# Order of VectorE's work inside each attention step: row maximum first, then the former unit's reciprocal, then low parts, with the queries' low parts last

**Profiler page.** One profiled execution on the slowest core, in us unless ns is written; L12 is line 12 of the kernel. 1 busy time (PEld: TensorE's weight loads), 2 busy tenths in 40 slices (PEclk: granted clock), 3 DMA queues, 4 the chain that ended last, 5 costly groups with the idle time before them and its releaser, 6 DMA issues.

```text
span 3088.2 us, 52132 instructions
## 1 busy us (share of the span) xinstructions
PE 2898.9 (94%) x19771; PEld 2765.0 (90%) x19771; DVE 1883.2 (61%) x3302; ACT 1114.5 (36%) x2297; POOL 496.9 (16%) x444
## 2 busy tenths in 40 slices
PE   7999999999999999999888888888899999999999
PEld 6999999999999998999777677775698999999999
DVE  6323357766677752467456676674625777666773
ACT  3000123333333331332356555564513333333331
POOL 4112330000000031000254333332233000000000
PEclk9999999999999999999789999998899999999999
DMA  3111111111111113310100000002030111111112
GB/s 119 48 41 48 42 34 49 49 35 46 48 48 48 48 42 104 136 44 31 54 1 1 1 1 1 1 22 83 22 113 31 52 45 48 38 48 48 48 48 79
DMA packets 52738, 142.26 MB, mean 46 GB/s; under 512 B 8618, under 2 KB 23850, under 8 KB 51242
## 3 DMA queue, kind: packets, MB, share of 16 engines
q1 hardware_dynamic: 52586, 140.22, 13.1%
HBM read 125.53 MB, written 18.73 MB: 47 GB/s over the span
## 4 chain that ended last, share of the span: by engine, by line
PE 72%; DVE 15%; ACT 6%; issue 5%; POOL 1%; DMA 1%; SPq 0%; DVEq 0%; ACTq 0%; POOLq 0%
PE acc L121 40%; PE acc L454 7%; PE acc L896 7%; DVE x L700 3%; PE acc L1520 3%; PE aux L1579 3%; PE aux L454 3%; PE acc L473 2%; ACT p L1705 2%; DVE nmax L1996 2%; DVE pt_l L1647 2%; ACT pt_h L1654 1%; DVE clo L684 1%; PE acc L1485 1%; POOL p L1776 1%
## 5 line engine op out<-in xcount | busy, mean ns | idle before, releaser
L121 PE MATMUL acc<-mhi,whi 128*128 128x364 f32 x1536 | 342.8, 332 | 10.8 <-DVE mlo L187 10.8
L121 PE MATMUL acc<-mhi,wlo 128*128 128x364 f32 x1536 | 340.4, 330 | 0.0
L121 PE MATMUL acc<-mlo,whi 128*128 128x364 f32 x1536 | 340.1, 330 | 0.0
L121 PEld LDWEIGHTS acc<-mhi,whi 128*128 128x128 f32 x1536 | 268.1, 189 | 12.7 <-issue 10.2
L103 ACT ACTIVATE whi<-raw 128x1024 fp32r<-128x1024 f32 x112 | 117.9, 1053 | 428.1 <-PE acc L121 400.9
L121 PEld LDWEIGHTS acc<-mlo,whi 128*128 128x128 f32 x1536 | 268.6, 189 | 0.0
L121 PEld LDWEIGHTS acc<-mhi,wlo 128*128 128x128 f32 x1536 | 268.3, 189 | 0.0
L1776 POOL TENSOR_SCALAR p<-p,coef,gates 128x640 f32<-128x640 f32 (+7 forms) x256 | 199.7, 787 | 380.1 <-DVE coef L1942 379.4
L454 PE MATMUL acc<-bh,chi 128*128 128x272 f32 x1176 | 246.8, 291 | 9.5 <-DVE x L700 9.5
L454 PE MATMUL acc<-bl,chi 128*128 128x272 f32 x1176 | 242.9, 288 | 0.0
L454 PE MATMUL acc<-bh,clo 128*128 128x272 f32 x1176 | 242.7, 288 | 0.0
(11 more groups left out here) (261 smaller groups left out, 6535.2 us busy)
## 6 DMA issues: line engine op xcount, KB each, us to landing
raw<-in_w_units_dram SPq DMA_DIRECT2D x168, 512.0 KB, 3.2
rraw<-in_w_rows_dram SPq DMA_DIRECT2D x9, 1024.0 KB, 5.2
x<-in_xT_dram SPq DMA_DIRECT2D x8, 546.0 KB, 8.3
x_spill<-x SPq DMA_DIRECT2D x1, 4368.0 KB, 16.4
x<-x_spill SPq DMA_DIRECT2D x8, 546.0 KB, 4.4
out_yT_dram<-x SPq DMA_DIRECT2D x8, 546.0 KB
cc<-in_cmp_pool_dram SPq DMA_DIRECT2D x16, 256.0 KB, 2.8
out_s_win_dram<-in_cache_win_dram SPq DMA_DIRECT2D x1, 3968.0 KB
```

The costliest lines, as they stand in the source:

```text
L121: ins = pe.matmul(st.acc[:, 3 * m_set + n, 0:PIECE], w[:, slot, c:c + P], h[:, k, n * PIECE:(n + 1) * PIECE], start=(k == 0 and n_pass == ...
```

**Starting point.**

- median of 3 executions: 3087.53 us (3085.63 to 3090.74)
- the profiled execution: 3089.98 us, span 3088.2 us
- PE busy: 2898.9 us (94% of the span)
- DVE busy: 1883.2 us (61%)
- ACT busy: 1114.5 us (36%)
- POOL busy: 496.9 us (16%)
- attention, about: 1503 to 2230 us from the span's start

**Task.**

```python
def chunk(args):                       # 128 queries
    qc, gc, c0 = args
    s_c = jnp.einsum('bqgrd,bngd->bqgrn', qc, kc) * scale      # compressed blocks
    p_c = masked_softmax(s_c, m_c)
    o_c = jnp.einsum('bqgrn,bngd->bqgrd', p_c.astype(vc.dtype), vc)
    imp = p_c.sum(axis=3)
...
    top_v, top_i = lax.top_k(imp, k_sel)                       # selected blocks
...
    p_s = masked_softmax(s_s, m_s[:, :, :, None, :])
    o_s = jnp.einsum('bqgrk,bqgkd->bqgrd', p_s.astype(vg.dtype), vg)
...
    p_w = masked_softmax(s_w, m_w)                             # sliding window
    o_w = jnp.einsum('bqgrk,bkgd->bqgrd', p_w.astype(wr.dtype), wr[:, :, 1])
    return gc[..., 0:1] * o_c + gc[..., 1:2] * o_s + gc[..., 2:3] * o_w
```

**Change tried.** The items' work on VectorE is put into functions, and the order within a step becomes: the mask or the row maximum of item n, the reciprocal of unit n-1, the steps that are due for the compressed part, the low parts of unit n-2, the queries' or compressed low part of item n, and the group's sum. No instruction is added, removed or resized, and the other engines' programs are the same.

```diff
--- before.py
+++ after.py
@@ -1941,6 +1941,50 @@
             dve.wait_ge(st.p_ready, un - 3)
         dve.reciprocal(coef, st.sums[:, un % 4, 0:nh]).then_inc(st.coef_step, 1)
 
+    def query_low(n, i, half):
+
+        hs = slice(8 * half, 8 * half + 8)
+        dve.wait_ge(st.q_hi, 2 * i + half + 1)
+        dve.tensor_tensor(st.qb[:, i % 2, hs, :], st.sets[n % 2].rearrange("p (h t) -> p h t", t=P),
+                          st.qa[:, i % 2, hs, :].bitcast(F32), ALU.subtract).then_inc(st.set_free[n % 2], 1)
+
+    def compressed_low(n, i):
+
+        dve.wait_ge(st.pct_hi, i + 1)
+        dve.tensor_tensor(st.pct[:, i, :, 1, :], st.sets[n % 2][:, 0:512].rearrange("p (g t) -> p g t", g=NKV),
+                          st.pct[:, i, :, 0, :].bitcast(F32), ALU.subtract).then_inc(st.set_free[n % 2], 1)
+
+    def with_mask(n, i):
+
+        rows, nk = ROWS[i], 32 if i < 8 else 64
+        s = st.sets[n % 2][0:rows, 0:NH * nk].rearrange("p (h k) -> p h k", h=NH)
+        pc = st.pc[0:rows, 0:NH * nk].rearrange("p (h k) -> p h k", h=NH)
+        former = {7: 6, S_TILE: 7}.get(i, i - 1)
+        dve.wait_ge(st.s_ready, n + 1)
+        if former >= 0:
+            dve.wait_ge(st.s_ready, plan.index[("pct", former)] + 1)
+        add = (st.cadd_p[:, i, :] if i < 8 else st.cadd_s[0:rows, :]).unsqueeze(1).to_broadcast([rows, NH, nk])
+        dve.tensor_tensor(pc, s, add, ALU.add).then_inc(st.set_free[n % 2], 1)
+        taken(st, dve, n)
+        dve.tensor_reduce(st.cmax[0:rows, :], pc, AX.X, ALU.max).then_inc(st.c_max, 1)
+
+    def maximum(n, it):
+
+        un, nh = plan.unit[it], plan.n_heads(it)
+        s = st.sets[n % 2]
+        dve.wait_ge(st.s_ready, n + 1)
+        if it[0] == "su":
+            dve.tensor_tensor(s[:, PAST:PAST + 8], s[:, PAST:PAST + 8], st.smask[:, :], ALU.add).then_inc(
+                st.su_masked, 1)
+            dve.wait_ge(st.su_masked, 2 * it[1] + it[2] + 1)
+        w, stride = Plan.width(it)
+        offset = plan.parts(it)[1]
+        if nh == 1:
+            scores = s[:, offset:offset + w].unsqueeze(1)
+        else:
+            scores = s[:, 0:nh * stride].rearrange("p (h k) -> p h k", h=nh)[:, :, 0:w]
+        dve.tensor_reduce(st.nmax[:, un % 4, 0:nh], scores, AX.X, ALU.max, negate=True).then_inc(st.max_ready, 1)
+
     due = {}
     for n, it in enumerate(plan.items):
         if it[0] == "cmp":
@@ -1950,53 +1994,21 @@
                     due.setdefault(n + 6 + late, []).append((step, it[1]))
 
     for n in plan.steps():
+        it = plan.items[n] if n < len(plan.items) else (None, None)
+        if it[0] == "cmp":
+            with_mask(n, it[1])
+        elif it[0] in ("u", "su"):
+            maximum(n, it)
+        if plan.unit_at(n - 1):
+            coefficients(plan.unit_at(n - 1))
         for step, arg in due.get(n, []):
             step(arg)
-        if plan.unit_at(n - 1):
-            coefficients(plan.unit_at(n - 1))
-        if n < len(plan.items):
-            it = plan.items[n]
-            kind, i = it[0], it[1]
-            s, free = st.sets[n % 2], st.set_free[n % 2]
-            rows = ROWS[i] if kind != "su" else P
-            if kind in ("u", "su", "cmp"):
-                dve.wait_ge(st.s_ready, n + 1)
-            if kind == "qt" and i < 8:
-                hs = slice(8 * it[2], 8 * it[2] + 8)
-                dve.wait_ge(st.q_hi, 2 * i + it[2] + 1)
-                dve.tensor_tensor(st.qb[:, i % 2, hs, :], s.rearrange("p (h t) -> p h t", t=P),
-                                  st.qa[:, i % 2, hs, :].bitcast(F32), ALU.subtract).then_inc(free, 1)
-            if kind == "pct" and i < 8:
-                dve.wait_ge(st.pct_hi, i + 1)
-                dve.tensor_tensor(st.pct[:, i, :, 1, :], s[:, 0:512].rearrange("p (g t) -> p g t", g=NKV),
-                                  st.pct[:, i, :, 0, :].bitcast(F32), ALU.subtract).then_inc(free, 1)
-            if kind == "cmp":
-                nk = 32 if i < 8 else 64
-                pc = st.pc[0:rows, 0:NH * nk].rearrange("p (h k) -> p h k", h=NH)
-                former = {7: 6, S_TILE: 7}.get(i, i - 1)
-                if former >= 0:
-                    dve.wait_ge(st.s_ready, plan.index[("pct", former)] + 1)
-                add = (st.cadd_p[:, i, :] if i < 8 else st.cadd_s[0:rows, :]).unsqueeze(1).to_broadcast([rows, NH, nk])
-                dve.tensor_tensor(pc, s[0:rows, 0:NH * nk].rearrange("p (h k) -> p h k", h=NH), add,
-                                  ALU.add).then_inc(free, 1)
-                taken(st, dve, n)
-                dve.tensor_reduce(st.cmax[0:rows, :], pc, AX.X, ALU.max).then_inc(st.c_max, 1)
-            elif kind in ("u", "su"):
-                un, nh = plan.unit[it], plan.n_heads(it)
-                if kind == "su":
-                    dve.tensor_tensor(s[:, PAST:PAST + 8], s[:, PAST:PAST + 8], st.smask[:, :], ALU.add).then_inc(
-                        st.su_masked, 1)
-                    dve.wait_ge(st.su_masked, 2 * it[1] + it[2] + 1)
-                w, stride = Plan.width(it)
-                offset = plan.parts(it)[1]
-                if nh == 1:
-                    scores = s[:, offset:offset + w].unsqueeze(1)
-                else:
-                    scores = s[:, 0:nh * stride].rearrange("p (h k) -> p h k", h=nh)[:, :, 0:w]
-                dve.tensor_reduce(st.nmax[:, un % 4, 0:nh], scores, AX.X, ALU.max, negate=True).then_inc(
-                    st.max_ready, 1)
         if plan.unit_at(n - 2):
             pt_low(dve, st, plan, plan.unit_at(n - 2))
+        if it[0] == "qt" and it[1] < 8:
+            query_low(n, it[1], it[2])
+        elif it[0] == "pct" and it[1] < 8:
+            compressed_low(n, it[1])
         for key in plan.finish.get(n, []):
             group, i, g = plan.group[key], key[1], key[2]
             dve.wait_ge(st.o_half, i * NKV + g + 1)
```

**After the run.** New time over old: 1.0043, so close to no change.

The changed kernel took 3107.78 us (median of 5 executions, 3097.61 to 3108.19); the kernel before, timed beside it, 3090.74 us (5 executions, 3085.63 to 3094.99). The ratio is 1.0043 with a 95% interval of 1.0024 to 1.0061: slower by 0.43%, some 13 us. The forecast was a gain of 11 us, with a range that ended at 3095 us. It was wrong, in the sign too.

What follows compares the result with a forecast made beforehand. In attention no engine is full, and TensorE's idle time, about 100 us, is all that an order can win. The terms 12 + 5 + 3 - 9 = 11 us gained gave 3077 us, range 3058 to 3095 us.

Steps and rivals of the forecast that it cites:

- three gains against one loss: In attention: 12 us from the earlier maximum, 5 from low parts, 3 from due steps, against 9 lost to later reciprocals.
- The maximum can run beside the former exponential: VectorE in attention: the 904 ns maximum overlaps the former exponential; a fifth of 61.3 us waiting, 12 us, gained.
- Low parts last and due steps later win 5 and 3 us: VectorE in attention: query low parts behind those transposes await win 5 us; due steps leaving the maximum's front win 3 us.
- 9 us lost to late reciprocals: In attention, the reciprocal and GpSimd's multiplication behind it come up to 904 ns later, 9 us taken as lost.
- most have one more item of TensorE's work as slack: TensorE's transposes, waiting 60.6 us in 66 places for GpSimd: most have slack, so only 9 us lost.
- The way to the other side: Attention: maximum waits for late scores, holding reciprocal; 40 us lost against 20 gained, 3108 us; chance of over 0.2% slower 0.15.

**Why the prediction was wrong.**

The prediction weighed three gains against one loss. The gains were about right; the loss was taken far too small, and so the sign came out wrong.

**The main cause.** VectorE works in program order, and the change put an instruction whose input is ready (the reciprocal of the former unit's sums) behind one that often waits (the row maximum of scores that TensorE is still making). GpSimd can't scale the probabilities before the reciprocal, and TensorE's transposes need the scaled ones. From the end of an exponential to the start of its reciprocal passed 0.32 us in the mean before and 1.47 us after; TensorE's idle time that GpSimd ends, ahead of the transposes, rose from 16.2 to 67.4 us. Part of that rise is a wait that changed its name, as the waits there that VectorE's low parts end fell from 51.4 to 21.3 us; all idle time ahead of the transposes rose by 21.3 us. With that swap alone in the old order the kernel was 0.78% slower (0.45 to 1.12%), some 24 us; with all of the change but that swap it was 0.34% faster (0.17 to 0.50%), some 10 us. Together that is the 0.43% measured. Moving the reciprocal back once more made the kernel 4.56% slower than before and the GpSimd-ended idle time 187.3 us.

**"The maximum can run beside the former exponential": right, for a third of them.** 65 of 192 maxima started before the former exponential had ended, none before the change. ScalarE's waits for a maximum fell from 101.1 to 62.9 us, though with the reciprocal back in front and the rest of the change kept they fell to 75.3 us too. A fifth of VectorE's 61.3 us in front of the reciprocal, 12 us, was put down as gain. With the reciprocals left out, so that nothing was held behind the maximum, the kernel ran 14 us faster than with the reciprocal first. That run also spares VectorE the reciprocals, so the early maximum's own part is at most about 14 us; 12 us isn't contradicted, and isn't shown either.

**"Low parts last and due steps later win 5 and 3 us": right in sum.** The kernel with these moves and the reciprocal still ahead of the maximum was 10.5 us faster than before (5 to 15 by the interval), against 8 forecast. Which of the two moves wins how much isn't shown: by central values each is worth some 5 us, and neither stands clear of its interval. The forecast counted 14 of the queries' low parts where the kernel has 16, two of them just ahead of the stretch that it read; nothing hangs on it.

**"9 us lost to late reciprocals": the step that failed.** Against a run in which nothing is held, the changed kernel stood 1.0043 - 0.9920 = 1.2% higher, 38 us. Some of that is the reciprocals' own time; the swap alone, net of what the early maximum wins, cost 24 us. So by the central value the term was at least 24 us and not 9 (the interval of the swap reaches down to 14 us). With the 12 us that the prediction itself gave to the early maximum it is 24 + 12 = 36 us, an estimate, and four times the 9.

Two arguments made it small. One was that the hold is a maximum's length, at most 0.9 us. It isn't: 0.9 us is the mean of the maxima, the longest took 1.23 us, and the maximum waits for its scores, and the reciprocal waits along. VectorE stood 79.5 us in front of maxima for scores, 51.5 us before; in the samples the reciprocal came 2.95 us after the exponential in the mean, against 0.14 us, and 1.33 against 0.34 us in the tiles. In the tiles that is 1.0 us more in the mean, little over the 0.9, so the larger error lies in the other argument, that "most have one more item of TensorE's work as slack". Nine us are only ten such delays, and the trace of before spoke against it: TensorE's weight loads already stood 60.6 us in 66 places for GpSimd. In 18 of these units GpSimd ended the matmuls' wait too; in 40 a low part did, and the transposes started only 0.16 to 0.93 us after GpSimd had finished. Over all 192 units they started less than 1 us after it in 90. After the change the weight loads stood 99.3 us in 98 places, and GpSimd ended the matmuls' wait in 73.

**The way to the other side, named in advance, is what happened.** It had the maximum waiting for late scores with a finished exponential's reciprocal behind it, 40 us lost against 20 us gained, and a time of 3108 us. The measured median was 3107.78 us. That the two agree to 1 us is luck: the forecast counted 20 us from 3087.5 us, and by the ratio the loss was 13 us. The chance of 0.15 was small for a way whose two halves could be read off the trace of before, the scores' waits (51.5 us in front of maxima) and the little slack.

**Where it cost.** Not where the holds are longest. In the samples a reciprocal came 2.95 us after its exponential in the mean, but TensorE waited only 0.8 us for GpSimd there; in the tiles' 176 units it came 1.33 us after (0.34 us before), and nearly all of the 67.4 us lie there. With the reciprocal first in the samples' and compressed steps only, 63.0 us of them stayed, and the kernel was 0.18% slower than before (0.00 to 0.36%). That is 0.52%, some 16 us, slower than with the reciprocal first everywhere, which is what the holds in the tiles' other steps cost, net of the early maximum's gain there. What the rest cost, some 8 us by the central values, isn't clear of the intervals. Tiles 4 to 6 took 310.5 us before, 310.2 us after, and 302.3 us with the reciprocal first, in one profile of each: there the loss shows as a gain that didn't come.

The Trainium skill, in Perfetto Trace Analysis under Tensor Engine Instruction (MATMUL, LD_WEIGHTS), says that ScalarE, VectorE and GpSimd execute as strict FIFOs. This case's trace agrees for VectorE. One sample unit after the change had its sums written at 2143.81 us, and these lines followed on VectorE:

```profile
2147.26 0.17 DVE L1977 TENSOR_TENSOR acc<-acc,smask 128x8 f32<-128x8 f32 x1 [3.40 <-PE acc L1504]
2147.47 0.43 DVE L1986 TENSOR_REDUCE nmax<-acc 128x1 f32<-128x264 f32 x1
2147.82 0.15 DVE L1942 RECIPROCAL coef<-sums 128x1 f32<-128x1 f32 x1
```

The engine stood idle for 3.40 us with a reciprocal ready, and took it only after the mask and maximum in front of it, 4.01 us late.

**What to carry to other kernels.**

On an engine that takes its instructions in order, place work by when its input is ready, not by how much its consumer wants it: a short instruction whose input is ready (here 0.17 us) goes ahead of a long one that may wait for another engine, since the wait of the first in line is paid by all behind it. Before moving a producer back, look for its consumer in the waits: one that already keeps the bottleneck engine waiting (here its weight loads in 66 of 192 units) has little slack. How little is read by pairing: from the producer's end to the consumer's start it was less than 1 us in 90 units. When the strongest rival in a forecast is a chain whose every link shows in the waits of before, it deserves more than a small chance.

**What the runs showed of the hardware beyond that.**

A hold costs more once it closes a loop: with the reciprocal behind the low parts of the unit before, VectorE waits for the transposes, which wait for GpSimd, which waits for VectorE's last reciprocal. VectorE's waits for ScalarE's copies of the transposes were 78.8 us in the changed kernel and 186.7 us in that one, and GpSimd ended 187.3 us of TensorE's idle time. The swap alone raised the mean hold from 0.32 to 1.47 us and cost 24 us. In the changed kernel, where it was 1.47 us too, a further 1.8 us, to 3.25 us, cost about 128 us (4.13%, 1.0456 - 1.0043).

TensorE's granted clock can be mistaken for an effect of the change. The samples' stretch before, after, and with the reciprocal first (three kernels; the column before the DMA share is the mean grant as a part of 2.4 GHz):

```profile
2112.10:2169.00 56.90, 48.85 (x390) 31.58 (x388) 17.89 (x65) 18.11 (x73) 8.75 (x16) 0.80 0.41 117
```

```profile
2129.20:2190.00 60.80, 55.53 (x393) 34.84 (x392) 16.59 (x64) 18.20 (x73) 8.41 (x15) 0.72 0.39 109
```

```profile
2104.10:2161.30 57.20, 51.52 (x385) 32.38 (x383) 17.85 (x64) 16.76 (x66) 8.47 (x15) 0.73 0.39 113
```

After the change nearly the same matmuls were busy 6.7 us longer, with the grant at 0.72 and not 0.80, which is more time at the lower level of 1.2 GHz. The holds don't account for it. From the first sample's scores to the last's passed 54.7 us before (grant 0.82) and 59.0 us after (0.71). With the samples' reciprocals early it was 57.0 us (all reciprocals first) and 57.2 us (first in the samples' and compressed steps), at 0.73 in both. With them late it was 57.2 us at 0.73 (the swap alone) and 54.7 us at 0.78 (the reciprocal later still), as short as before. So of the 13.9 us between the two profiles of attention some 4 us are in a stretch whose length doesn't follow the reciprocal's place. The first tile is open in the same way: 40.1 to 45.2 us with the grant at 0.63 and 0.58, and 1.8 us more of idle time. Over all of attention the clock mostly went with TensorE's idle time: a mean grant of 0.93 with 90.4 us idle (no reciprocals), 0.92 with 99.1 (reciprocal first), 0.91 with 105.2 (before) and 114.3 us (after), 0.90 with 125.3 us (the swap alone) and 0.89 with 210.7 us (the reciprocal later still). Busy time went with it, 611.5, 622.6, 626.0, 630.7, 635.1 and 659.5 us for the same matmuls. The kernel with the queries' low parts ahead again doesn't fit: 124.6 us idle, a grant of 0.92 and 623.4 us busy. The Trainium skill, in TensorE: Matmul & The Clock Gate under Part 1: The HAM clock gate, ties the granted clock to how busy the array has lately been. Six of these seven profiles agree as totals over attention, one doesn't, and no run here changed the clock by itself.
